# A four-layer trunk of pooling and gated linear attention: the attention step laid out in a new order

## What was changed

In the pooling layers the first block's gate product may go ahead of its other product, and at the last block of a layer the second half's elementwise work goes ahead of the output projection. In the attention layers the one stage A is cut into Q (product), Q2 and Q3 (scaling), V and Zm (gate product); the gate multiplication Dz and the gated outputs Y of a chunk go into the step after it; the transpose of the decayed keys (K) and the output product (D) go behind the output projection of the chunk before (E). The sum of squares (`stageF`) is called inside E, between the two halves of the projection, and writes bank 4 in place of bank 5. Both halves are computed before the first residual add. Sums of squares of `h` and the folding of weights that were split over two engines are now all on ScalarE. `before` is the output projection left over from the layer before; it is now called in the first step behind the gate product.

```diff
--- before.py
+++ after.py
@@ -447,7 +447,7 @@
             Wc = W[:, 0:4096].rearrange("p (fc kc n) -> p fc kc n", fc=4, kc=8)
             Wz = W[:, 4096:8192].rearrange("p (kc fc n) -> p fc kc n", kc=8, fc=4)
             Wo = W[:, 12288:16384].rearrange("p (oc n) -> p oc n", oc=4)
-            def stageA(bi, q):
+            def stageA(bi, q, zfirst=False):
                 c0, n, tiles = blocks[bi]
                 par = bi % 2
                 Ub, bU = U[par][q]
@@ -461,6 +461,9 @@
                             ins = e.matmul(dst[:, f, 0:n], lhsT=Wm[:, 2 * q + f, kc, :],
                                            rhs=hnT[:, kc, c0:c0 + n], start=(kc == 0), stop=(kc == 7))
                     return ins
+                zmm = lambda: P.op("pe", lambda e: mm(e, Wz, pzz), rd_h + [Wb[s][1]], PB(2, 3))
+                if zfirst:
+                    zmm()
                 P.op("pe", lambda e: mm(e, Wc, pu), rd_h + [Wb[s][0]] + b_Wc[s], PB(0, 1))
                 if bi == 0:
                     P.op("act", lambda e: e.memzero(Ub[:, :, 0:16]), [], [bU])
@@ -469,7 +472,8 @@
                     Up, bUp = U[1 - par][q]
                     P.op("act", lambda e: e.activation(out=Ub[:, :, 0:16], in_=Up[:, :, pn:pn + 16], func=AF.Copy), [bUp], [bU])
                 P.op("act", lambda e: e.activation(out=Ub[:, :, 16:16 + n], in_=pu[:, :, 0:n], func=AF.Copy), PB(0, 1), [bU])
-                P.op("pe", lambda e: mm(e, Wz, pzz), rd_h + [Wb[s][1]], PB(2, 3))
+                if not zfirst:
+                    zmm()
                 P.op("act", lambda e: e.activation(out=Zb[:, :, 0:n], in_=pzz[:, :, 0:n], func=AF.Silu), PB(2, 3), [bZ])
                 if w == 2:
                     fin, bF = (SA, SB)[par][q]
@@ -528,7 +532,7 @@
                         P.op("dve", lambda e, half=half, nt=nt, ti=ti, po=po: e.tensor_tensor(
                             out=h[0:nt, ti, half * 512:(half + 1) * 512], in0=h[0:nt, ti, half * 512:(half + 1) * 512],
                             in1=po[0:nt, :], op=ALU.add), PB(pbi) + [hb[ti]], [hb[ti]])
-                if g == 3 and not lastl:
+                if g == 3 and not lastl and bi < 6:
                     for t_ in tiles:
                         stats_sq(t_, "act")
                 if bi == NBLK - 1 and ui + 2 < len(units):
@@ -544,11 +548,11 @@
                 G = groups[g]
                 slot = (lambda a=True: norm.step(ring(), a)) if g == 0 else (lambda a=True: None)
                 if k == 4 * NBLK - 1 and nxt is not None:
-                    slot = lambda a=True: nxt.step(ring())
+                    slot = lambda a=True: nxt.step(ring(), a)
                 if k == 4 * NBLK - 2 and nxt is not None:
                     rstd_of(0, 11)
                     nxt.scale(0)
-                G["A"](bi, 0)
+                G["A"](bi, 0, k == 0 and before is not None)
                 if k == 0 and before is not None:
                     before()
                 slot()
@@ -562,10 +566,15 @@
                 if late:
                     fold(ui0 + g + 1, 2 * (bi - 4) + 1, ring(), "act")
                 G["A2"](bi, 0)
+                if k == 4 * NBLK - 1:
+                    G["A2"](bi, 1)
                 if k >= 1:
                     pg_, pb_ = divmod(k - 1, NBLK)
                     groups[pg_]["O"](pb_)
-                G["A2"](bi, 1)
+                if k < 4 * NBLK - 1:
+                    G["A2"](bi, 1)
+                elif nxt is not None:
+                    nxt.scale(2)
                 if g == 0:
                     norm.scale(2 * k + 5)
                 if k == 1 and before is not None:
@@ -639,7 +648,7 @@
         pgate = bank(3)[:, 0:256].rearrange("p (f m) -> p f m", f=2)
         patt = bank(4)[:, 0:128]
         pkdT = bank(2)[:, 0:128].bitcast(BF16)
-        pss = bank(5)[:, 0:128]
+        pss = bank(4)[:, 256:384]
         po = bank(5).rearrange("p (f m) -> p f m", f=4)
         pS = [bank(6), bank(7)]
 
@@ -683,9 +692,8 @@
                 P.op("act", lambda e: e.activation(out=Ek[par][:, :, 0:n], in_=cum[:, :, 0:n], func=AF.Exp, scale=1.0 / 16),
                      [b_cum], [b_Ek])
 
-            def stageA(ci, mid=None, afterqk=None, midz=None):
-                c0, n, ti = chunks[ci]
-                par = (hd + ci) % 2
+            def stageQ(ci):
+                c0, n, ti = chunks[ci]
 
                 def mqk(e):
                     ins = None
@@ -696,14 +704,27 @@
                                                rhs=hnT[:, kc, c0:c0 + n], start=(kc == 0), stop=(kc == 7))
                     return ins
                 P.op("pe", mqk, [hnTb[ti], Wb[s][0]], PB(0))
+
+            def stageQ2(ci):
+                c0, n, ti = chunks[ci]
+                par = (hd + ci) % 2
                 if not skip(ci):
                     P.op("dve", lambda e: e.scalar_tensor_tensor(out=qe[par][:, :, 0:n], in0=pq[:, 0:2, 0:n], scalar=0.0625,
                                                                  in1=Eq[par][:, :, 0:n], op0=ALU.mult, op1=ALU.mult),
                          PB(0) + [bE[par]], [bQ[par]])
                 P.op("dve", lambda e: e.tensor_tensor(out=ke[par][:, :, 0:n], in0=pq[:, 2:4, 0:n], in1=Ek[par][:, :, 0:n], op=ALU.mult),
                      PB(0) + [b_Ek], [bQ[par]])
-                if afterqk is not None:
-                    afterqk()
+
+            def stageQ3(ci):
+                c0, n, ti = chunks[ci]
+                par = (hd + ci) % 2
+                for dc in range(2):
+                    P.op("act", lambda e, dc=dc: e.activation(out=kdT[par][:, dc, 0:n], in_=ke[par][:, dc, 0:n], func=AF.Copy,
+                                                              scale=Eq[par][:, dc, n - 1:n]), [bQ[par], bE[par]], [bQk[par]])
+
+            def stageV(ci):
+                c0, n, ti = chunks[ci]
+                par = (hd + ci) % 2
 
                 def mv(e):
                     ins = None
@@ -712,25 +733,20 @@
                     return ins
                 P.op("pe", mv, [hnTb[ti], Wb[s][1]], PB(2))
                 P.op("act", lambda e: e.activation(out=vb[par][0:n, :], in_=pv[0:n, :], func=AF.Copy), PB(2), [bV[par]])
-                for dc in range(2):
-                    P.op("act", lambda e, dc=dc: e.activation(out=kdT[par][:, dc, 0:n], in_=ke[par][:, dc, 0:n], func=AF.Copy,
-                                                              scale=Eq[par][:, dc, n - 1:n]), [bQ[par], bE[par]], [bQk[par]])
-                if mid is not None:
-                    mid()
-
-                def mz(e, ecs):
+
+            def stageZm(ci):
+                if skip(ci):
+                    return
+                c0, n, ti = chunks[ci]
+
+                def mz(e):
                     ins = None
-                    for ec in ecs:
+                    for ec in range(4):
                         for kc in range(8):
                             ins = e.matmul(pz[:, ec, 0:n], lhsT=Wz[:, kc, ec * 128:(ec + 1) * 128], rhs=hnT[:, kc, c0:c0 + n],
                                            start=(kc == 0), stop=(kc == 7))
                     return ins
-                if not skip(ci):
-                    P.op("pe", lambda e: mz(e, (0, 1)), [hnTb[ti], Wb[s][2]], PB(1))
-                if midz is not None:
-                    midz()
-                if not skip(ci):
-                    P.op("pe", lambda e: mz(e, (2, 3)), [hnTb[ti], Wb[s][2]], PB(1))
+                P.op("pe", mz, [hnTb[ti], Wb[s][2]], PB(1))
 
             def stageZ(ci):
                 if skip(ci):
@@ -742,7 +758,7 @@
                 P.op("act", lambda e: e.activation(out=sg[:, :, 0:n], in_=sg[:, :, 0:n], func=AF.Ln, bias=1.0), [bsg[par]], [bsg[par]])
                 P.op("act", lambda e: e.activation(out=sg[:, :, 0:n], in_=sg[:, :, 0:n], func=AF.Exp, scale=-1.0), [bsg[par]], [bsg[par]])
 
-            def stageC(ci, scan=None):
+            def stageC(ci):
                 c0, n, ti = chunks[ci]
                 par = (hd + ci) % 2
 
@@ -755,8 +771,9 @@
                     P.op("pe", matt, [bQ[par]], [b4a])
                     P.op("dve", lambda e: e.tensor_tensor(out=attm[par][0:n, 0:n], in0=patt[0:n, 0:n], in1=tri[0:n, 0:n], op=ALU.mult),
                          [b4a, b_const], [bA[par]])
-                if scan is not None:
-                    scan()
+            def stageK(ci):
+                c0, n, ti = chunks[ci]
+                par = (hd + ci) % 2
 
                 def mkd(e):
                     ins = None
@@ -784,9 +801,22 @@
                     return ins
                 P.op("pe", mo, [bV[par], bA[par], bQ[par]] + ([b_Sb] if ci > 0 else []), PB(5))
                 P.op("act", lambda e: e.activation(out=o2[:, :, 0:n], in_=po[:, :, 0:n], func=AF.Square), PB(5), [b_o2])
+
+            def stageDz(ci):
+                if skip(ci):
+                    return
+                c0, n, ti = chunks[ci]
+                par = (hd + ci) % 2
                 sg = sgs[par]
```

(101 more changed lines are left out.)

## What the kernel has to compute

```python
D_MODEL = 1024; BATCH = 8; SEQ = 2048; N_META = 16; D_INNER = 2048
POOL_WINDOWS = (2, 4, 8, 16); GLA_HEADS = 4   # key width 256, value width 512 per head

def pool_mixer(h, w_in, w_grp, scale, w_out):
    u, z = jnp.split(h @ w_in, 2, axis=-1)
    # per channel group gi (512 channels): trailing mean of u over window w, minus u -> t
    y = jnp.einsum('blgc,gcd->blgd', t, w_grp).reshape(B, L, D_INNER)
    y = y * scale * jax.nn.silu(z)
    return y @ w_out

def gla_mixer(h, w_in, w_gate2, b_gate, head_norm, w_out):
    q, k, v, z, glr = jnp.split(h @ w_in, [...], axis=-1)
    log_a = jax.nn.log_sigmoid((glr @ w_gate2 + b_gate).astype(jnp.float32)) / 16.0
    def step(S, inp):                       # one chunk of one head
        qb, kb, vb, lab = inp
        cum = jnp.cumsum(lab, axis=2)
        qe = qb * jnp.exp(cum)
        ke = kb * jnp.exp(-cum)
        att = jnp.where(mask, jnp.einsum('bhtd,bhsd->bhts', qe, ke), 0.0)
        o = jnp.einsum('bhts,bhse->bhte', att, vb) + jnp.einsum('bhtd,bhde->bhte', qe, S)
        g_tot = cum[:, :, -1]
        kd = kb * jnp.exp(g_tot[:, :, None, :] - cum)
        S_new = jnp.exp(g_tot)[..., None] * S + jnp.einsum('bhsd,bhse->bhde', kd, vb)
        return S_new, o
    o = o * lax.rsqrt(jnp.mean(o * o, axis=-1, keepdims=True) + EPS)   # per head
    o = o.reshape(B, L, D_INNER) * head_norm.astype(jnp.float32)
    y = o.astype(h.dtype) * jax.nn.silu(z)
    return y @ w_out

def reference(...):
    h = concatenate([meta, x])              # 16 + 2048 rows
    for i in range(4):                      # pool, attention, pool, attention
        h = h + mixer_i(rmsnorm(h, norm_i), ...)
    return rmsnorm(h, final_norm)[:, N_META:]
```

## Baseline

| what | us |
|---|---|
| median of 3 runs | 2078.85 |
| the profiled execution's own time | 2077.78 |
| its span on the slowest core | 2076.2 |
| TensorE busy (share) | 1970.0 (95%) |
| VectorE busy | 1559.2 (75%) |
| ScalarE busy | 1230.0 (59%) |
| TensorE busy in 560 to 1040 (attention) | 469.67 of 480 |
| VectorE and ScalarE busy there | 362.07 and 352.18 |
| TensorE busy in 1040 to 1060 (attention to pooling) | 13.41 of 20, granted clock 0.93 |
| the same in 1060 to 1080 | 17.59 of 20, granted clock 0.90 |

### One profiled run, no edit

One profiled execution on the slowest core, in us unless ns is written; L12 is line 12 of the kernel. 1 busy time (PEld: TensorE's weight loads), 2 busy tenths in 40 slices (PEclk: granted clock), 3 DMA queues, 4 the chain that ended last, 5 costly groups with the idle time before them and its releaser, 6 DMA issues.

```text
span 2076.2 us, 55025 instructions; the slowest of 8 cores (2065.6 to 2076.2 us)
## 1 busy us (share of the span) xinstructions
PE 1970.0 (95%) x20056; PEld 1422.0 (68%) x20056; DVE 1559.2 (75%) x2865; ACT 1230.0 (59%) x2732; POOL 104.9 (5%) x148
## 2 busy tenths in 40 slices
PE   4999999989999999999989999998999999999997
PEld 3667676757777767767657767775677677676775
DVE  4868777877777777777767678787777677677787
ACT  2433223467777767767743422334777677677887
POOL 3210000000000000000012100000000000000000
PEclk9999999999999999999999999999999999999999
DMA  9421405040050050040040404043100401300011
GB/s 238 83 46 39 72 1 82 3 81 2 12 83 2 2 83 2 2 73 2 2 72 1 73 12 72 3 80 53 31 2 12 83 2 21 64 2 2 32 63 73
DMA packets 14973, 86.28 MB, mean 42 GB/s; under 512 B 2498, under 2 KB 2754, under 8 KB 6516
## 3 DMA queue, kind: packets, MB, share of 16 engines
q0 software_dynamic: 10720, 70.46, 19.4%
q1 hardware_dynamic: 3988, 12.30, 1.6%
HBM read 137.47 MB, written 8.39 MB: 70 GB/s over the span
## 4 chain that ended last, share of the span: by engine, by line
PE 70%; DVE 11%; ACT 9%; issue 8%; DMA 1%; DVEq 1%; ACTq 0%; SPq 0%; POOL 0%; POOLq 0%
PE ps L461 19%; PE ps L524 11%; PE ps L845 8%; PE ps L695 8%; PE ps L711 7%; PE ps L725 6%; PE ps L313 2%; DVE arena L791 2%; DVE arena L807 2%; PE ps L801 2%; PE ps L782 2%; ACT arena L742 1%; DVE hnb L371 1%; PE ps L387 1%; DVE arena L700 1%
## 5 line engine op out<-in xcount | busy, mean ns | idle before, releaser
L461 PE MATMUL ps<-hnT,W 128*128 128x256 bf16 (+1 forms) x4096 | 466.3, 274 | 3.6 <-ACT arena L470 1.3
L461 PEld LDWEIGHTS ps<-hnT,W 128*128 128x128 bf16 x4096 | 400.8, 98 | 68.0 <-issue 4.6
L725 PE MATMUL ps<-hnT,W 128*128 128x128 bf16 (+1 forms) x4224 | 266.9, 217 | 0.0
L849 DVE SCALAR_TENSOR_TENSOR h<-ps,arena,h 128x512 f32<-128x512 f32 (+1 forms) x264 | 197.5, 748 | 89.5 <-PE ps L845 60.8
L725 PEld LDWEIGHTS ps<-hnT,W 128*128 128x128 bf16 x4224 | 241.8, 97 | 28.3 <-issue 1.3
L695 PE MATMUL ps<-hnT,W 128*128 128x128 bf16 (+1 forms) x4288 | 258.6, 218 | 0.0
L711 PE MATMUL ps<-W,hnT 128*128 128x512 bf16 (+1 forms) x1088 | 257.1, 379 | 0.0
L524 PE MATMUL ps<-W,arena 128*128 128x512 bf16 (+1 forms) x1088 | 250.8, 384 | 6.3 <-DVE arena L507 6.3
L845 PE MATMUL ps<-W,arena 128*128 128x512 bf16 (+1 forms) x1056 | 255.9, 386 | 0.0
L528 DVE TENSOR_TENSOR h<-h,ps 128x512 f32<-128x512 f32 (+1 forms) x272 | 185.4, 686 | 90.3 <-PE ps L524 81.5
L695 PEld LDWEIGHTS ps<-hnT,W 128*128 128x128 bf16 x4288 | 243.1, 99 | 3.4 <-issue 1.3
(11 more groups left out here) (84 smaller groups left out, 2506.0 us busy)
## 6 DMA issues: line engine op xcount, KB each, us to landing
W<-wpack POOLq DMA_DIRECT2D x56, 1024.0 KB, 14.9
out<-h SPq DMA_DIRECT2D x16, 512.0 KB, 2.7
h<-x POOLq DMA_DIRECT2D x7, 1024.0 KB, 26.5
W<-wpack POOLq DMA_DIRECT2D x8, 512.0 KB, 13.6
gbc<-pool_norm SPq DMA_DIRECT2D x2, 512.0 KB
h<-x SPq DMA_DIRECT2D x1, 1024.0 KB, 15.6
gbc<-gla_norm SPq DMA_DIRECT2D x2, 512.0 KB
gbc<-final_norm SPq DMA_DIRECT2D x1, 512.0 KB
```

Source lines behind the costliest of these rows:

```text
L461: ins = e.matmul(dst[:, f, 0:n], lhsT=Wm[:, 2 * q + f, kc, :], rhs=hnT[:, kc, c0:c0 + n], start=(kc == 0), stop=(kc == 7))
L725: ins = e.matmul(pz[:, ec, 0:n], lhsT=Wz[:, kc, ec * 128:(ec + 1) * 128], rhs=hnT[:, kc, c0:c0 + n], start=(kc == 0), stop=(kc == 7))
L849: P.op("dve", lambda e, half=half, pout=pout: e.scalar_tensor_tensor(out=h[0:n, ti, half * 512:(half + 1) * 512], in0=pout[0:n, :], scalar ...
```

## A guess before measuring

TensorE, busy 1970 of 2076 us, was taken to bound the kernel. From 2079 us the forecast took 14 us for the joins and 5 us kept of the 24 us saved in attention steps: 2060 us, range 2036 to 2086.

## Measured

The kernel needs nearly the same time, 0.47% more.

The changed kernel takes 2090.4 us (median of 8 runs) against 2078.95 us for the kernel before on the same chip: the ratio is 1.0047, with a 95% interval of 1.0035 to 1.0059. It is slower by some 10 us, and the prediction (2060 us, range 2036 to 2086) missed both in sign and in range.

The account below looks back on a forecast made before the run.

Parts of the forecast that it names:

- The late inverse root: Attention step: root ready at about 8.4 us, then 6.4 us of VectorE work before the output projection may start.
- The size of the stall: Attention step: chain of 14.8 us against 14.5 in two unstalled steps of 8.6 each, a stall near 0.15 us.
- The saving of 24 us: Attention steps: the 0.18 us wait before the transpose of the decayed keys goes, over 132 steps; 5 us kept.
- The joins: Between layers: a 4.2 us wait and most of 7.5 us covered; with less clock loss, 14 us gained.
- the wait of 4.2 us for the last gated outputs: End of the second layer: half of the 8.3 us of waiting, to be covered by the next layer's products.
- The other side of the forecast: Attention steps: root chain 0.5 us longer, step about 9.0 us, some 29 us over 132 steps, 2094 us; slower: chance 0.20.

## Looking back

### Why the prediction was wrong

**The main cause.** The forecast was 2060 us and faster; the kernel became 0.47% slower (2090.4 against 2078.95 us). The largest part of the loss is a new stall in the attention steps. In the 60 light ones (those away from the first and last head and from a change of head) TensorE's output projection waits for the gated outputs of the chunk before. In the new order VectorE computes these after scaling query and key and after the state updates of the same step, and the scaling can't begin before the query-key product ends. In the trace of the changed kernel, from the start of that product: scaling begins at 2.13 us, takes 0.87, state updates 1.51, outputs 1.71 to their end, 0.14 to the handover: the projection starts at 6.36 us. Before the change it started at 6.38 us, behind the attention product and the transposes of the keys. The sum of squares (0.10 us) and the transposes (0.11 us), formerly ahead of the projection, now come behind it, and the light step grew from 8.77 to 8.97 us, 15.0 us over the 60 steps. With the four output instructions shortened to one (the head norm's factors left out), and nothing else changed, the projection started at 5.96 us and the step fell to 8.56 us, the same as in the kernel before with the same shortening. That shows the cause for the light steps. It is not the whole loss: with short outputs in both kernels the new order still took 2039.4 and 2040.0 us against 2031.0, though the light steps were equal. The rest is a sum of gains and losses elsewhere, told below.

**The late inverse root.** The prediction saw a stall for the gated outputs, but started the chain at the inverse root: root at 8.4 us, two residual adds, and from there to the outputs. The root was indeed late (VectorE idle 1.31 us before the adds), and this was VectorE's largest idle time in the step. It was not what bound the light step: with the root made early that idle time vanished, 1.22 us of it appeared before the scaling instead, which began at 2.13 us as before, and the projection still started at 6.36 us. The step that failed is the choice of the event at which the chain starts: the end of the query-key product, which the prediction left out, and not the root. The two were close. From the rows of the changed kernel the root's own chain would close in 8.76 us (an estimate: 2.33 from the projection to the adds, 1.52 to the gate multiplication, 0.68 for it, 4.23 from the scaling to the next projection), 0.21 us under the measured 8.97, and these are the 0.21 us that the scaling waited for the product.

Outside the light steps the late root did cost time. In the changed kernel, at the end of the second layer, its two small ScalarE operations stand behind an activation of the pooling layer, with a table load of 1.28 us ahead of each kind. VectorE waits 5.04 us for the root, and TensorE 4.60 us for VectorE:

```profile
1058.08 1.28 ACT L477 ACT_TABLE_LOAD   x1
1059.37 0.62 ACT L477 ACTIVATE arena<-ps 128x544 bf16<-128x544 f32 x1
1060.02 1.28 ACT L859 ACT_TABLE_LOAD   x1
1061.31 0.26 ACT L859 ACTIVATE arena<-ps,epsc 128x1 f32<-128x1 f32 x1
1061.66 0.20 ACT L861 ACTIVATE arena<-arena 128x1 f32<-128x1 f32 x1
...
1061.97 1.60 DVE L883 SCALAR_TENSOR_TENSOR h<-ps,arena,h 128x512 f32<-128x512 f32 x2 [5.04 <-ACT arena L861]
...
1063.72 1.01 PE L387 MATMUL ps<-idtri,hnb 128*128 128x128 bf16 x8 [4.60 <-DVE h L883]
```

With the root made early, TensorE's wait there was 1.43 us, and the stretch from the second layer to the fourth shrank from 435.4 to 427.4 us (432.4 before the change). The light steps gave 4.7 us in that run and the last head of the last layer 7.9; the first heads took 12.1 back, and the mean span came to 2070.5 us, against 2082.6 for the changed kernel and 2069.9 for the kernel before.

**The size of the stall.** The forecast was a floor of 8.6 us and 0.15 us of stall. The floor was right: both kernels with the shortened outputs ran light steps of 8.56 us. The root's chain, at the estimated 8.76 us, would have given 0.20 us, near the forecast; the chain from the query-key product gave more. The stall measured 0.41 us (8.97 - 8.56; or 0.52 us between attention product and projection where 0.11 is enough).

**The saving of 24 us.** It was counted as a wait of 0.18 us before the projection that disappears in 132 steps, and 5 us of it were kept. Of that wait the place was right and the gain wrong: when the projection moved ahead of the transposes, another input of it, the gated outputs, arrived only at the same point of the step. The saving was also counted for too many steps. The kernel before already ran 13 of its 60 light steps in 8.56 to 8.57 us, and the first head's steps fell only from 9.97 to 9.90 us.

**The joins.** 14 us were forecast. With the old joins put back into the changed kernel, the ratio to the kernel before was 1.0080 (1.0064 to 1.0096), against 1.0071 (1.0053 to 1.0089) with the new ones. That is no gain that can be told from zero in the time of the slowest core, and 3.6 us in the mean span of the cores. At the first join of the trace, TensorE's idle times of 3.0, 2.3 and 1.7 us became 5.2, 0.8 and 1.8 us. There VectorE had a backlog (scans, gated outputs of the last blocks, residual adds and the scaling of the next tile, from 409.22 to 422 us with pauses of 0.17 us at most), and moving TensorE's work about leaves that as long as it was. At the other join the forecast had the wait of 4.2 us for the last gated outputs covered by the next layer's products. That wait went, but the transposes behind them waited 4.60 us for the late root, as shown above. The granted clock from 1060 to 1080 us was 0.83 (0.90 before the change, 1.00 with the root early), so the clock gave nothing back.

**What was not foreseen.** The changes of head became 9.6 us shorter in the mean of the cores (18 steps; 14.2 us on the two slowest cores), against 14.6 us lost in the light steps. In the trace of the kernel before TensorE waited up to 1.9 us at such a change to write the sum of squares. VectorE had been reading the outputs from the same bank until 0.14 us before; the changed kernel has that sum in another bank. That the bank is the reason was not tried by itself. Against it, the last head of the last layer lost 8.5 us: its steps rose from 8.88 to 9.50 us. There a fourth VectorE instruction, the final scaling of a tile (1.27 us), stands between the outputs and the mask of the attention product, and the sum of squares, now in the mask's bank, waits for both:

```profile
2001.41 1.27 DVE L909 SCALAR_TENSOR_TENSOR h<-h,rstd,gbc 128x1024 f32<-128x1024 f32 x1
...
2003.03 0.24 PE L856 MATMUL ps<-ones,arena 128*128 128x1 bf16 x4 [0.37 <-DVE arena L772]
```

With the sum of squares back in the middle of the gate product, and the root early with it, these steps took 8.87 to 8.95 us; the two parts of that edit were not separated.

**The other side of the forecast.** The prediction named as its rival a chain longer by 0.5 us, a step of 9.0 us and 2094 us. The step came out at 8.97 and the time at 2090.4, by another chain than the one named, so that the figures nearly agree is luck: the rival put the growth in 132 steps, and it was in 60 of them and in the last head, offset at the changes of head. What stays open is why, with short outputs, the first heads' steps take 9.90 us in the new order and 9.66 in the old (5.3 us in all), and the 1 to 3 us at the start and the end of the span.

### What to carry to other kernels

When an instruction of the bounding engine is moved ahead of the thing that it waited for, list its other inputs with the time at which each arrives within a step: the next latest becomes the wait, and whatever was moved behind the instruction is added to the step. A large idle time on another engine (1.31 us here) proves nothing until the event that ends the next wait is found; here a smaller one of 0.21 us, behind it, told the true start of the chain. Ask this at each place anew: the same late root that cost nothing in a light step held TensorE for 4.60 us where two layers meet. And where one ScalarE and one VectorE queue serve a whole step, as the Trainium skill says in "PSUM — Partial Sum Buffer", section "Engine vs sequencer instructions", their queues are strictly first in, first out. The runs are in line with it: moving the 1.71 us of outputs forward without anything else grew the step from 8.97 to 10.01 us. Shortening the outputs in place from 1.71 to 0.68 us helped both orders, by 44.6 us in the old and 48.4 in the new (mean spans); it leaves out the head norm's factors, so it is a measurement and not a kernel to use.

### What the runs showed of the hardware

Small loops close quickly. Three arrangements of the same instructions gave light steps of 9.14, 9.25 and 10.01 us, each with a different wait in front: a copy of the keys, a PSUM bank, the residual adds. The PSUM bank alone, 4 or 5 for a column of 128 numbers, was worth 45 us of the kernel (2146.1 against 2101.2 us with both the root and the outputs early), since a product into one part of a bank waited, by the kernel's own semaphores, for a read of another part. The Trainium skill asks for this in "PSUM — Partial Sum Buffer", section "PSUM bank collisions raise a hardware error": to guard PSUM by bank and quadrant, not by address. No run here left such a guard out.

Moving a small ScalarE operation past a layer's end can cost table loads. In the 40 us behind the start of the second layer's last step, the trace of the changed kernel has three loads of 1.28 us on ScalarE; the kernel before and the changed kernel with the root early have one.
